# Branch stage: the first reads of gate sums wait for the last head's last scores and transposes alone

### Which function is being tuned?

```python
y_a = sliding_window_attention(q_a, k_a, v_a, sinks) @ w_br_swa      # (1024, 512) @ (512, 1024)
y_b = forgetting_attention(q_b, k_b, v_b, f_b + b_forget) @ w_br_fox # (1024, 512) @ (512, 1024)
gates = sigmoid(gate_logits).reshape(B, S, 2, 1024)
mixed = gates[:, :, 0] * y_a + gates[:, :, 1] * y_b
h = h + mixed @ w_mix_out
```

### What was edited?

SyncE's five waits ahead of the first two groups of gate reads are replaced by two: the last scores of head 7 (`f_scored`), and the transposes of head 7's last `u` = 1 tile (`f_turned`). No instruction on any other engine is added, removed or moved.

```diff
-            on.wait_ge(*f_valued.of(7, 0, 0))
-            on.wait_ge(*f_added.of(7, 0))
-            on.wait_ge(*o_low_end.all())
-            on.wait_ge(*o_low.all())
-            on.wait_ge(*o_high.all())
+            on.wait_ge(*f_scored.of(7, 0, 1))
+            on.wait_ge(*f_turned.of(7, 1, 1))
             fetch_gates(0)
             fetch_gates(1)
             for j in ts:
```

### What did one profiled run look like?

How to read it: one execution, slowest core, us unless ns; L and a number is a source line. 1 busy time by engine, 2 the same in 40 slices (tenths; PEclk the granted TensorE clock), 3 DMA queues, 4 the chain that set the end, 5 groups by cost and what they waited for, 6 DMA issues and landing times.

```text
span 1786.4 us, 21129 instructions
## 1 busy us (share of the span) xinstructions
PE 1738.9 (97%) x8437; PEld 1461.0 (82%) x8437; DVE 1121.7 (63%) x1425; ACT 700.6 (39%) x1089; POOL 268.1 (15%) x350
## 2 busy tenths in 40 slices
PE   7999999999899999999999999999999999999998
PEld 7887877887898788887888888888887788888886
DVE  5652565543996876589848866974887256445423
ACT  5332465652896331553233323323344244233212
POOL 2000021211785225100000000000002132000101
PEclk9999999999999999999999999999999999999999
DMA  5777977687661772283272255227211112211222
GB/s 179 264 261 277 326 248 244 236 328 189 131 143 60 254 277 105 84 288 135 71 288 100 84 212 212 95 94 282 71 48 36 59 60 101 65 54 41 78 112 94
DMA packets 137811, 280.69 MB, mean 157 GB/s; under 512 B 9520, under 2 KB 29552, under 8 KB 134256
## 3 DMA queue, kind: packets, MB, share of 16 engines
q1 hardware_dynamic: 137712, 279.33, 46.1%
HBM read 212.16 MB, written 67.14 MB: 156 GB/s over the span
## 4 chain that ended last, share of the span: by engine, by line
PE 82%; DVE 7%; ACT 3%; DMA 2%; issue 2%; POOL 2%; SPq 1%; POOLq 0%; ACTq 0%; DVEq 0%
PE PS L710 13%; PE PS L711 13%; PE PS L712 13%; PE PS L955 10%; PE PS L956 10%; PE PS L957 10%; PE PS L686 3%; PE PS L847 2%; PE PS L849 2%; PE PS L848 2%; DVE WB L1871 1%; POOL TF L2156 1%; DMA RAW<-in_w_br_swa 1%; PE PS L869 1%; PE PS L814 1%
## 5 line engine op out<-in xcount | busy, mean ns | idle before, releaser
L1061 ACT ACTIVATE WH<-WB 128x2048 fp32r<-128x2048 f32 x56 | 107.3, 1916 | 295.1 <-PE PS L957 239.7
L710 PE MATMUL PS<-UH,RHL 128*128 128x512 f32 (+1 forms) x512 | 191.5, 374 | 4.3 <-DVE UL L1476 2.4
L1476 DVE TENSOR_TENSOR WB<-WB,WH 128x2048 fp32r<-128x2048 f32 x56 | 128.2, 2289 | 99.7 <-ACT WH L1061 99.7
L712 PE MATMUL PS<-UH,RHL 128*128 128x512 f32 (+1 forms) x512 | 190.1, 371 | 0.0
L711 PE MATMUL PS<-UL,RHL 128*128 128x512 f32 (+1 forms) x512 | 190.0, 371 | 0.0
L955 PE MATMUL PS<-WH,AH 128*128 128x512 f32 x448 | 175.1, 391 | 4.0 <-DVE H L1832 2.3
L955 PE MATMUL PS<-AH,WH 128*128 128x512 f32 x448 | 174.6, 390 | 0.0
L956 PE MATMUL PS<-WB,AH 128*128 128x512 f32 x448 | 174.4, 389 | 0.0
L957 PE MATMUL PS<-WH,AL 128*128 128x512 f32 x448 | 174.4, 389 | 0.0
L957 PE MATMUL PS<-AH,WB 128*128 128x512 f32 x448 | 174.3, 389 | 0.0
L956 PE MATMUL PS<-AL,WH 128*128 128x512 f32 x448 | 174.3, 389 | 0.0
(11 more groups left out here) (256 smaller groups left out, 3807.5 us busy)
## 6 DMA issues: line engine op xcount, KB each, us to landing
WB<-in_w_ff SPq DMA_DIRECT2D x32, 1024.0 KB, 9.2
AH<-uf_scratch SPq DMA_DIRECT2D x21, 1024.0 KB, 5.3
AL<-uf_scratch SPq DMA_DIRECT2D x21, 1024.0 KB, 7.4
GX<-gates_scratch SPq DMA_DIRECT2D x64, 256.0 KB, 3.5
gates_scratch<-GST SPq DMA_DIRECT2D x56, 256.0 KB, 4.2
H<-in_x SPq DMA_DIRECT2D x16, 512.0 KB, 8.7
RAW<-in_w_in SPq DMA_DIRECT2D x16, 512.0 KB, 6.9
UH<-ugT_scratch SPq DMA_DIRECT2D x8, 1024.0 KB, 7.1
```

The lines of the kernel that those rows point to most:

```text
L710: pe.matmul(o_ap, sh, mh, start=first, stop=False)
L712: ins = pe.matmul(o_ap, sl, mh, start=False, stop=last)
L1061: return act.activation(dst, src, ACT.Copy, **more)
L1476: return dve.tensor_tensor(dst, src, high.bitcast(F32), ALU.subtract)
```

### How long did it take before?

| what | value |
|---|---|
| median of 3 runs | 1789.91 us (1787.5 to 1790.75) |
| the profiled execution, own time | 1788.2 us |
| span of its profile | 1786.4 us |
| TensorE (PE) busy | 1738.9 us, 97% |
| VectorE (DVE) busy | 1121.7 us, 63% |
| ScalarE (ACT) busy | 700.6 us, 39% |
| mean granted clock of TensorE | 0.995 of full speed |
| PE share of the chain that ended last | 82% |

### What happened to the run time?

About level: a run takes 0.21% less time than it did.

| what | before | after |
|---|---|---|
| median of 13 runs each | 1788.83 us | 1785.05 us (1782.73 to 1787.4) |
| ratio, 95% interval | | 0.9979 [0.9972, 0.9987] |
| span of the profile | 1786.4 us | 1783.9 us |

The change made the kernel 3.8 us faster (1788.83 - 1785.05), 0.21%. The spans differ by only 2.5 us, because the part ahead of the branch stage, whose instructions are the same in both kernels, took 1.7 us longer in the profiled execution of after. So single spans are no measure here; the stage itself is. The 1.7 us were there before the change could act: these are the last transposes of head 7 that the reads wait for, in before and then in after, and they end at 562.90 and at 564.59.

A forecast was written before the change was run, and what follows sets the result against it. The prediction took TensorE to bound the kernel, with one hole costing about 4.0 us, slow clock included, and nothing added on any engine: 1789.9 - 4.0 = 1785.9 us, in a range of 1783.5 to 1788.8.

The forecast's parts named there:

- the hole with the slow clock: TensorE after the second token block's last matmul: 13 starts take 7.03 us instead of about 3.0, costing about 4.0 us.
- the reads go about 7.8 us earlier: First gate reads, issued after the last head's transposes near 562.9 instead of at 570.78 us, land near 569.
- VectorE's first gate sum right behind its last low part: VectorE at the start of the branch stage: first gate sum begins at 570.7 instead of 576.6 us, when its splits are done.
- the freeing multiplication end near 580.3 us: VectorE's multiplication that frees TensorE's bank ends near 580.3 us instead of 586.2.
- TensorE want the bank 3.7 us later: TensorE wants the freed bank at 584.0 us, leaving 3.7 us of slack, so the whole hole should go.
- The fear that early reads would slow the end of the last head: 2 MB of reads delay the last head's steps, TensorE pauses near 568 us, clock drops: 1794 us; slower had chance 0.05.
- no new hole would open: Later blocks of the branch stage: reads move with the sums; a block takes TensorE 10.9 us, VectorE about 8.8 us.

### Why was the prediction right, and where it was too loose?

The forecast was 1785.9 us, 4.0 us faster; measured were 1785.05 us and 3.8 us (ratio 0.9979, interval 0.9972 to 0.9987). The forecast time was counted from a median of 3 runs of the kernel before (1789.91 us), 1.1 us above the median of 13 (1788.83), so the gain is the number to compare.

**The main cause.** TensorE had one hole in the branch stage, the stretch in which the products of the two attention branches are made, block by block of 128 tokens. It stood idle for 2.23 us, because the PSUM bank it needed was freed late by a multiplication on VectorE, and that multiplication was late because the reads of the gate logits were issued late. Behind the hole the granted clock fell to the lower of its levels (1.2 GHz; 0.50 from 587.2 to 590.5 us): three matmuls still started at the usual pace, then the starts came every 0.43 us instead of every 0.23 us for seven steps. These are the first and the last start of that stretch in the kernel before:

```profile
587.48 0.63 PE L711 MATMUL PS<-OBL,RHL 128*128 128x512 f32 x1
...
590.47 0.46 PE L712 MATMUL PS<-OBH,RHL 128*128 128x512 f32 x1
```

The forecast priced the hole with the slow clock at 4.0 us. With the reads early, the hole and every slow matmul are gone and the stage (from the first to the last start of the matmuls that read the low part of the forgetting branch) is 4.1 us shorter (75.5 against 79.6 us), while everything behind it takes 1138.8 against 1138.9 us. The Trainium skill, in "TensorE: Matmul & The Clock Gate", section "Wait — 56ns, not 53.3ns?", gives 426.7 ns between starts of matmuls of 512 columns at the lower clock and 215.7 ns at the higher; the 0.43 us here agree, the 0.227 us at full clock (24 starts from 580.23 to 585.67 in the changed kernel) are 5% above it.

**The times of the steps.** The forecast had the reads go about 7.8 us earlier, VectorE's first gate sum right behind its last low part of the attention output, the freeing multiplication end near 580.3 us and TensorE want the bank 3.7 us later. The trace has 7.8 us, the sum right behind, 580.2 us (581.86 less the 1.7 us by which that execution came late) and 3.8 us. The fear that early reads would slow the end of the last head did not come true: from the end of the transposes that release the reads (564.59) to the start of the second token block (574.79) the trace shows no idle time of TensorE in the changed kernel, and from these transposes to the first matmul on `OBL` it took 4.96 us, against 4.95 before.

**What made the hole.** The gates of a block come in two halves of the columns, each with a buffer of its own. It was the first half's path, two reads in series into one buffer: the read, its sum, the read for the next block and the sum of that, which stands ahead of the freeing multiplication in VectorE's list. With only the first half's reads early the hole vanished (stage 3.2 us shorter, 2.1 us measured); with only the second half's early 1.78 us of it stayed, and the time can't be told from that of the kernel before (ratio 1.0, 0.9991 to 1.0009). With the reads left late and only that sum, with a low part behind it, moved behind the multiplication, the hole at 584 us vanished too; the stage was 2.2 us shorter, as TensorE then waited 1.65 us for the next weights, and the measured 1.3 us do not clear zero. And it was a threshold: reads 2.9 us earlier gave the same 0.9979 as reads 7.8 us earlier, and reads 2.6 us later than before cost 2.9 us (1.3 to 4.5).

**Where it was too loose.** The forecast said that no new hole would open since a block takes TensorE 10.9 us and VectorE about 8.8. The changed kernel has no new hole, but the reason is wrong: the average hides the fourth block. There VectorE also splits the next weights, 4.63 us, and then waits 4.04 us for gates, because SyncE issues the weight reads first (599.46 and 604.90) and the gate reads behind them at 608.03. VectorE's timeline of the changed kernel:

```profile
604.72 4.63 DVE L1476 TENSOR_TENSOR RHL<-RAW,RHL 128x1024 fp32r<-128x1024 f32 x4
...
614.60 1.22 DVE L1770 TENSOR_TENSOR G<-GX,GX 128x1024 f32<-128x1024 f32 x1 [4.04 <-DMA GX<-gates_scratch]
...
616.94 0.68 DVE L1786 TENSOR_TENSOR Y<-PS,G 128x512 f32<-128x512 f32 x1
```

That multiplication ends at 617.62 and TensorE wants the bank at 618.31: 0.7 us of slack. How early the first reads went has no part in it. TensorE wants the bank 10.28 us after these gate reads are issued (618.31 - 608.03), before the change too (620.72 - 610.44), so they moved together. From the start of the sum to the end of the multiplication it takes 3.02 us (617.62 - 614.60). That leaves 7.26 us from the issue to the start of the sum, and what decides is how long the reads take:

| the kernel | from issue to sum | TensorE idle |
|---|---|---|
| the changed kernel | 6.57 us | none |
| first reads held back 2.6 us further | 6.72 us | none |
| the kernel before | 6.82 us | none |
| first reads 2.9 us earlier | 7.48 us | 0.22 us |
| only the second half's first reads early | 7.63 us | 0.37 us |
| only the first half's first reads early | 7.84 us | 0.58 us |
| hole filled with ten unused matmuls | 7.92 us | 0.66 us |

In each of the last four the idle time is the excess over 7.26 us. (With VectorE's order changed the reads took 7.78 us, but TensorE had stood still for 1.65 us shortly before, for the weights.) With one profile of each kernel, it is open why the reads took 6.6 to 6.8 us in three of them and 7.5 to 7.9 in the others, and whether other executions of the changed kernel meet the hole. This also bears on the filled hole: its granted clock stayed at 1.00, yet its stage was only 0.2 us shorter, as slower reads took back 1.3 us in two places. The change won its 4.1 us of the stage with 0.7 us to spare at a deadline that the prediction did not look at; that part is luck.

**What stays open.** How much of the 4.1 us the slow clock would cost by itself can't be said as one number: the 12 steps behind the hole took 4.41 us instead of 2.72, so it delayed TensorE by 1.7 us, but with the clock kept up in the filled hole the stage was only 0.2 us shorter, and the measured time (0.9987 to 1.0005) allows a gain of 1.7 us as well as none. Why the clock fell behind one hole and not behind another was not tried.

### What carries over to other kernels?

Here a wait that was wider than its buffer needed cost next to nothing until it reached a deadline, and then about a microsecond for each microsecond: find the deadline (when the busy engine wants the bank) and count back through what stands ahead of the release in the other engine's list, reads in series included. Before booking the whole gain, look for the next place on the same engine where the slack is small; averages per block don't show it. Set that slack against the scatter of what it waits for: here 0.7 us against reads that took 6.6 to 7.9 us.

### What did the runs show of the hardware?

- Granted clock and holes, one profile each: behind 2.23 us of idle time TensorE made three starts at the usual pace and then seven steps of 0.43 us; the granted clock was 0.50 from 587.2 to 590.5 us. In a hole of 5.18 us it fell while TensorE still stood idle (0.50 from 588.2 to 595.0 us, restart at 591.35), and again seven steps of 0.43 us followed. Behind 0.22, 0.37, 0.46, 0.58, 0.66, 1.65 and 1.78 us the starts came every 0.23 us after the first one or two.
- The gate sum takes 1.22 us when GpSimd is idle and 2.35 us when GpSimd's addition starts just ahead of it. GpSimd's and VectorE's timelines of the kernel before:

```profile
586.29 1.29 POOL L2180 TENSOR_TENSOR Y<-Y 128x512 f32<-128x512 f32 x1 [2.96 <-DVE Y L1786]
```

```profile
586.32 2.35 DVE L1770 TENSOR_TENSOR G<-GX,GX 128x1024 f32<-128x1024 f32 x1
```

The difference, 1.1 us, is about the length of GpSimd's addition (1.29 us). The Trainium skill, in "SBUF — State Buffer", section "SBUF: two separate sides", says that a VectorE operation with two SBUF inputs and a GpSimd operation that reads SBUF exclude each other for a whole instruction, the one that starts first going ahead; the trace agrees: GpSimd's addition, which reads both products in `Y`, started at 586.29 and VectorE's sum at 586.32.
- TensorE's same instructions ahead of the branch stage took 567.9 to 570.6 us over the eight profiles, while everything behind it took 1138.8 to 1139.1 us in all of them. The scatter of this kernel's times lies ahead of the stage, at least in these eight.
